# Delta rule: scores from unscaled queries and keys, with the sums of squares as columns that go into beta, the values and the output norm

**Trace summary.** How to read it: one execution, slowest core, us unless ns; L and a number is a source line. 1 busy time by engine, 2 the same in 40 slices (tenths; PEclk the granted TensorE clock), 3 DMA queues, 4 the chain that set the end, 5 groups by cost and what they waited for, 6 DMA issues and landing times.

```text
span 1913.3 us, 27611 instructions
## 1 busy us (share of the span) xinstructions
PE 1895.3 (99%) x10948; PEld 1638.9 (86%) x10948; DVE 1398.8 (73%) x1970; ACT 947.8 (50%) x1409; POOL 344.2 (18%) x543
## 2 busy tenths in 40 slices
PE   8999999999999999999999999999999999999998
PEld 8989999878888999988888888888888888888886
DVE  5686777676989888989989768665465686657675
ACT  6556566654544333444445465554444455544544
POOL 1025344351122222223223200000000000111000
PEclk9999999999999999999999999999999999999999
DMA  7455454555788877777888857755556543544563
GB/s 257 133 167 176 122 172 137 155 160 172 262 274 286 271 257 239 238 261 241 298 284 300 305 200 231 230 181 184 191 173 209 176 131 123 182 151 149 181 229 132
DMA packets 209744, 393.16 MB, mean 205 GB/s; under 512 B 13000, under 2 KB 62448, under 8 KB 208208
## 3 DMA queue, kind: packets, MB, share of 16 engines
q1 hardware_dynamic: 191248, 323.17, 51.6%
q0 software_dynamic: 18224, 68.17, 11.3%
q10 hardware_dynamic: 144, 0.07, 0.0%
HBM read 387.13 MB, written 4.23 MB: 205 GB/s over the span
## 4 chain that ended last, share of the span: by engine, by line
PE 94%; DVE 2%; ACT 2%; issue 1%; DMA 0%; SPq 0%; DVEq 0%; ACTq 0%
PE GB L2152 53%; PE GB L2179 18%; PE GB L2164 9%; PE GB L2167 5%; PE SB L415 1%; PE SB L1723 1%; PE SB L1715 1%; PE SB L819 1%; PE SB L784 1%; PE SB L1822 1%; PE SB L1829 1%; PE SB L1179 1%; ACT WH L2071 1%; DVE WL L2076 0%; DMA xin<-in_x 0%
## 5 line engine op out<-in xcount | busy, mean ns | idle before, releaser
L2076 DVE TENSOR_TENSOR WL<-raw,WH 128x1024 fp32r<-128x1024 f32 x605 | 732.3, 1237 | 197.4 <-ACT WH L2071 196.4
L2071 ACT ACTIVATE WH<-raw 128x1024 fp32r<-128x1024 f32 x605 | 621.7, 1057 | 320.5 <-PE GB L2152 227.1
L2152 PE MATMUL GB<-WH,uHL 128*128 128x512 f32 x1792 | 484.9, 392 | 0.0
L2152 PEld LDWEIGHTS GB<-WH,uHL 128*128 128x128 f32 x1792 | 333.3, 188 | 68.1 <-issue 0.5
L2179 PE MATMUL GB<-uHL,WH 128*128 128x256 f32 x2048 | 294.9, 287 | 1.6 <-DVE uHL L451 1.6
L2152 PE MATMUL GB<-WH,hHL 128*128 128x512 f32 x1024 | 279.5, 395 | 0.0
L2152 PE MATMUL GB<-WL,uHL 128*128 128x512 f32 x896 | 276.0, 389 | 0.0
L2179 PEld LDWEIGHTS GB<-uHL,WH 128*128 128x128 f32 x2048 | 265.6, 192 | 6.2 <-issue 3.4
L2152 PEld LDWEIGHTS GB<-WH,hHL 128*128 128x128 f32 x1024 | 190.6, 188 | 41.1 <-issue 2.7
L1409 DVE SCALAR_TENSOR_TENSOR macc<-wm,csil,macc 128x512 f32<-128x512 f32 x300 | 209.3, 745 | 2.8 <-DMA wm<-in_w_mod 1.7
L2152 PEld LDWEIGHTS GB<-WL,uHL 128*128 128x128 f32 x896 | 168.2, 188 | 35.4
(11 more groups left out here) (403 smaller groups left out, 1968.3 us busy)
## 6 DMA issues: line engine op xcount, KB each, us to landing
raw<-in_w_in SPq DMA_DIRECT2D x512, 512.0 KB, 4.6
raw<-in_w_out SPq DMA_DIRECT2D x96, 512.0 KB, 5.0
wm<-in_w_mod POOLq DMA_DIRECT2D x64, 512.0 KB, 5.5
wm<-in_w_mod POOLq DMA_DIRECT2D x64, 256.0 KB, 4.2
xin<-in_x SPq DMA_DIRECT2D x4, 512.0 KB, 5.7
E<-decay_rows POOLq DMA_DIRECT2D x4, 512.0 KB, 4.2
hres<-in_x POOLq DMA_DIRECT2D x1, 2048.0 KB, 10.8
cin<-in_ctx POOLq DMA_DIRECT2D x1, 2048.0 KB, 11.3
```

The source lines that it names most:

```text
L2071: e.activation(place(s)[0][:, :, :], raw[s % NR][:, :, :], ACT.Copy).then_inc(*wh.inc("WH", s))
L2076: e.tensor_tensor(low[:, :, :], raw[s % NR][:, :, :], f32(high[:, :, :]), sub).then_inc(*wl.inc("WL", s))
L2152: m = e.matmul(banks[j][:, :], x[:, c, 128 * j:128 * j + 128], w[:, k, :], start=i == 0 and k == 0 and n == 0, stop=i == 7 and k == 1 and ...
```

**Old kernel.**

| what | value |
|---|---|
| median of 3 runs | 1913.93 us (1913.25 to 1915.49) |
| span of the profiled execution | 1913.3 us |
| TensorE matmuls busy | 1895.3 us, 99% |
| VectorE busy | 1398.8 us, 73% |
| ScalarE busy | 947.8 us, 50% |
| GpSimd busy | 344.2 us, 18% |
| granted TensorE clock, 60 to 520 us | 1.00 of full speed |
| share of the chain of work that ended last | TensorE 94% |
| TensorE idle until GpSimd's normalised keys (line 796), 60 to 480 us | 0.5 us in all |

**Task.**

```python
qkv = _causal_conv_silu(dn_qkv, dn_conv_w)
dq, dk_, dv_ = jnp.split(qkv, 3, axis=-1)
dq = _l2norm(_heads(dq, DN_HEADS))
dk_ = _l2norm(_heads(dk_, DN_HEADS))
beta = jax.nn.sigmoid(dn_b)
...
kk = jnp.einsum('cbhtd,cbhsd->cbhts', kc, kc)
a_mat = jnp.where(strict, bc[..., :, None] * kk * decay_mat, 0.0)
rhs = jnp.concatenate([vc * bc[..., None], kc * (bc * jnp.exp(gam))[..., None]], axis=-1)
lhs = a_mat + jnp.eye(CHUNK, dtype=a_mat.dtype)
sol = lax.linalg.triangular_solve(lhs, rhs, left_side=True, lower=True, unit_diagonal=True)
qk = jnp.einsum('cbhtd,cbhsd->cbhts', qc, kc) * decay_mat
...
h_b = _rmsnorm(h_b, dn_norm_w)
```

**Modification.** Queries and keys are no longer divided by their norms. For each head and each half of the tokens a column of sums of squares is made, with the squares as stationary operand and one column of ones as the moving one: eight float32 matmuls of one column in place of two of 512. ScalarE adds epsilon and writes 8 columns in place of the logarithms and the exponential. The reciprocal of the keys' sums goes into beta (`kbe`, `knb`), its power by GpSimd (`kinv`) scales the values as ScalarE copies them out of PSUM, four copies of 128 columns in place of one of 512, and the queries' sums go into the epsilon of the output norm. The two GpSimd multiplications of 128x1024 per group are gone. The last four steps of a convolution's plan come earlier.

Left out below are the removal of `colNB`, the renumbering of the gate steps, and most lines of context.

```diff
@@ -113,7 +113,7 @@
 GATES = (7, 8, 10, 12, 13, 14, 15, 16, 19, 23, 24, 25, 26)
-CONVS = (1, 2, 3, 4, 5, 6, 10, 12, 13, 16)
+CONVS = (1, 2, 3, 4, 5, 6, 7.5, 9, 10, 10.5)
@@ -250,6 +249,11 @@
         rq = sb("rq", [128, 4, 2, 4])
+        ssq = sb("ssq", [128, 4, 2, 4])
+        ssk = sb("ssk", [128, 4, 2, 4])
+        kinv = sb("kinv", [128, 4, 2, 4])
+        kbe = sb("kbe", [128, 4, 2, 4])
+        knb = sb("knb", [128, 4, 2, 4])
         power = sb("power", [128, 16])
@@ -556,9 +560,7 @@
             e.wait_ge(*g_dve.at("b1"))
-            e.reciprocal(colBe[:, :, :], colBe[:, :, :]).then_inc(*g_dve.inc("b2"))
-            e.wait_ge(*g_dve.at("b2"))
-            e.tensor_scalar(colNB[:, :, :], colBe[:, :, :], -1.0, None, mul).then_inc(*g_dve.inc("be"))
+            e.reciprocal(colBe[:, :, :], colBe[:, :, :]).then_inc(*g_dve.inc("be"))
@@ -695,7 +697,8 @@
         cv_dve = steps("cv_dve", *[f"{j}{sh}" for j in range(4) for sh in (1, 2, 3)], "dst")
-        l2_pe, l2_act, l2_pool = steps("l2_pe", "s"), steps("l2_act", "sq", "ln0", "ln1", "ex"), steps("l2_pool", "n")
+        l2_pe, l2_act, l2_pool = steps("l2_pe", "s"), steps("l2_act", "sq", "ss"), steps("l2_pool", "f")
+        l2_dve = steps("l2_dve", "i", "b", "n")
         qk_pe, qp_dve = steps("qk_pe", "k1", "k3"), steps("qp_dve", "p0", "p1", "p2", "p3")
@@ -703,7 +706,7 @@
         qs_act = steps("qs_act", *(f"s{i}{h}" for i in range(2) for h in range(4)))
-        qs_pool = steps("qs_pool", "v", "r")
+        qs_pool = steps("qs_pool", "e", "m", "v", "r")
         qd_act = steps("qd_act", "y5", "z5", "y6", "z6", "W")
@@ -736,16 +739,13 @@
                 if m >= 2:
-                    e.wait_ge(*l2_pool.at("n", m - 2))
+                    e.wait_ge(*l2_pe.at("s", m - 2))
                 e.activation(sq[:, :, :], taken(kind, n), ACT.Square).then_inc(*l2_act.inc("sq", m))
...
                 e.wait_ge(*l2_pe.at("s", m))
-                for b in range(2):
-                    e.activation(sq[:, 2 * b:2 * b + 2, :], SB[2 + b][:, :], ACT.Ln,
-                                 bias=eps[:, 0:1]).then_inc(*l2_act.inc(f"ln{b}", m))
-                e.wait_ge(*l2_act.at("ln1", m))
-                e.activation(sq[:, :, :], sq[:, :, :], ACT.Exp, scale=-0.5).then_inc(*l2_act.inc("ex", m))
+                e.activation((ssq, ssk)[kind][:, n, :, :], SB[3][:, 0:8].rearrange("p (i h) -> p i h", i=2), ACT.Identity,
+                             bias=eps[:, 0:1]).then_inc(*l2_act.inc("ss", m))
                 yield
@@ -771,29 +771,42 @@
             yield
+            if kind == 1:
+                yield
+                yield
+                yield
+                e.wait_ge(*l2_act.at("ss", 2 * n + 1))
+                e.wait_ge(*g_dve.at("be"))
+                e.reciprocal(ssk[:, n, :, :], ssk[:, n, :, :]).then_inc(*l2_dve.inc("i", n))
+                e.wait_ge(*l2_dve.at("i", n))
+                e.tensor_tensor(kbe[:, n, :, :], ssk[:, n, :, :], colBe[:, :, 4 * n:4 * n + 4], mul).then_inc(*l2_dve.inc("b", n))
+                e.wait_ge(*l2_dve.at("b", n))
+                e.tensor_scalar(knb[:, n, :, :], kbe[:, n, :, :], -1.0, None, mul).then_inc(*l2_dve.inc("n", n))
+                yield
...
                 m = 2 * n + kind
-                for _ in range(8):
+                for _ in range(7):
                     yield
                 e.wait_ge(*l2_act.at("sq", m))
-                for b in range(2):
-                    claim(e, bank, 2 + b, l2_act.at(f"ln{b}", m))
-                    t = e.matmul(SB[2 + b][:, :], ones[:, :], squares[m % 2][:, 2 * b:2 * b + 2, :], start=True, stop=True,
-                                 skip_group_check=True)
+                claim(e, bank, 3, l2_act.at("ss", m))
+                for i in range(2):
+                    for h in range(4):
+                        t = e.matmul(SB[3][:, 4 * i + h:4 * i + h + 1], squares[m % 2][:, h, 128 * i:128 * i + 128], ones[:, 0:1],
+                                     start=True, stop=True, skip_group_check=True)
                 t.then_inc(*l2_pe.inc("s", m))
...
             n, kind = divmod(r, 3)
-            if kind < 2:
-                m = 2 * n + kind
+            if kind == 1:
                 for _ in range(9):
                     yield
-                e.wait_ge(*l2_act.at("ex", m))
-                e.tensor_tensor(taken(kind, n), taken(kind, n), squares[m % 2][:, :, :], mul).then_inc(*l2_pool.inc("n", m))
+                e.wait_ge(*l2_dve.at("i", n))
+                e.tensor_tensor(kinv[:, n, :, :], ssk[:, n, :, :], power[:, 0:8].rearrange("p (i h) -> p i h", i=2),
+                                ALU.pow).then_inc(*l2_pool.inc("f", n))
                 yield
@@ -812,7 +825,7 @@
                 if h == 0:
-                    e.wait_ge(*l2_pool.at("n", 2 * n + 1))
+                    e.wait_ge(*cv_dve.at("dst", 3 * n + 1))
                 claim(e, bank, SCORE_BANKS[h], qp_dve.at(f"p{h}", n))
@@ -831,10 +844,11 @@
                 if h == 0:
+                    e.wait_ge(*l2_dve.at("n", n))
                     e.wait_ge(*qe_act.at("E", n))
...
                         e.wait_ge(*qd_pe.at("o1", n - 1))
-                nb = [colNB[:, i, 4 * n + h:4 * n + h + 1] for i in range(2)]
+                nb = [knb[:, n, i, h:h + 1] for i in range(2)]
                 for o, s, c, f in ((PT[:, h, 0:256], a[:, 0:256], sc, E[:, h, 0:256]),
@@ -867,9 +881,13 @@
                 e.wait_ge(*qv_pe.at(f"t{i}", n))
-                if i == 0 and n:
-                    e.wait_ge(*qd_dve.at("R", n - 1))
-                e.activation(vt[:, i], SB[1 + i][:, :], ACT.Copy).then_inc(*qv_act.inc(f"v{i}", n))
+                if i == 0:
+                    e.wait_ge(*l2_pool.at("f", n))
+                    if n:
+                        e.wait_ge(*qd_dve.at("R", n - 1))
+                for h in range(4):
+                    a = e.activation(vt[:, i, h], SB[1 + i][:, 128 * h:128 * h + 128], ACT.Copy, scale=kinv[:, n, i, h:h + 1])
+                a.then_inc(*qv_act.inc(f"v{i}", n))
             yield
@@ -998,8 +1016,13 @@
         def norms_pool(e, n):
+            e.wait_ge(*l2_act.at("ss", 2 * n))
+            e.tensor_scalar(ssq[:, n, :, :], ssq[:, n, :, :], 4e-6, None, mul).then_inc(*qs_pool.inc("e", n))
             e.wait_ge(*qs_act.at("s13", n))
-            e.tensor_scalar(rq[:, n, :, :], rq[:, n, :, :], 4.0 / 128, 4e-6, mul, add).then_inc(*qs_pool.inc("v", n))
+            e.tensor_scalar(rq[:, n, :, :], rq[:, n, :, :], 4.0 / 128, None, mul).then_inc(*qs_pool.inc("m", n))
+            e.wait_ge(*qs_pool.at("e", n))
+            e.wait_ge(*qs_pool.at("m", n))
+            e.tensor_tensor(rq[:, n, :, :], rq[:, n, :, :], ssq[:, n, :, :], add).then_inc(*qs_pool.inc("v", n))
             e.wait_ge(*qs_pool.at("v", n))
@@ -1028,7 +1051,7 @@
             yield
-            be = [colBe[:, i, 4 * n:4 * n + 4].unsqueeze(2).to_broadcast([128, 4, 128]) for i in range(2)]
+            be = [kbe[:, n, i, :].unsqueeze(2).to_broadcast([128, 4, 128]) for i in range(2)]
             e.wait_ge(*qd_act.at("W", n))
...
             yield
```

More of the change, by code:

```diff
@@ L237, in hybrid_program @@
         colBe = sb("colBe", [128, 2, 16])
-        colNB = sb("colNB", [128, 2, 16])
         csil = sb("csil", [128, 32])
@@ L462, in hybrid_program @@
         g_act = steps("g_act", "H0", "H1", "t", "gb", "ip", "be", "me", "ml", "A", "E")
-        g_dve = steps("g_dve", "L0", "L1", "rb", "s", "sa", "ma", "b1", "b2", "be", "mb", "mq", "mc", "ms", "mr", "mp", "mo",
+        g_dve = steps("g_dve", "L0", "L1", "rb", "s", "sa", "ma", "b1", "be", "mb", "mq", "mc", "ms", "mr", "mp", "mo",
                       "f", "B", "sp", "na", "g", "rowG", "a", "M", "rowM", "x", "colA", "colEn", "colG")
```

**After the run.** Run time stayed within half a per cent, up by 0.31%.

| | median us | lowest to highest | ratio to before, 95% interval |
|---|---|---|---|
| before | 1913.6 | 1913.25 to 1916.21 | |
| after | 1919.5 | 1918.91 to 1921.71 | 1.0031 (1.002 to 1.0042) |

The account below looks back on a forecast made before the run. TensorE, busy for 99% of the span and in order, was taken as the limit. New passes of 15.4 to 16.8 us, less 13.6, less 0.5, gave 1 to 3 us more: 1915.5 us, between 1909.5 and 1921.

Parts of the forecast that it names:

- the likeliest case: Whole kernel: time stays within 0.2% of before, chance 0.63.
- slack: Where the change acts, ScalarE, VectorE and GpSimd have room beside TensorE, which is busy for 99% of the span.
- the small vector instructions: New VectorE instructions that come with the change: should cost next to nothing.
- the one wait of TensorE to go: TensorE's wait on GpSimd's normalised keys disappears: 0.5 us less.
- the 128 one-column passes: New sums on TensorE, each pass with its own 128x128 weight load: 0.120 to 0.131 us each, 15.4 to 16.8 us.
- the matmuls removed: Eight old blocks of sums on TensorE, each delaying the products by 1.70 us: 13.6 us go away.
- The way to a slower kernel that the forecast named: One-column passes on TensorE don't hide their loads: 24.2 us for 13.6, about 1924 us; slower by over 0.2%, chance 0.22.

**Why the time came within the range, and which step of the forecast failed.**

The forecast was no change that matters, 1 to 3 us more, at 1915.5 us; the kernel took 1919.5 us, 5.9 us more than before (ratio 1.0031, 1.002 to 1.0042). The number lies inside the forecast's range of 1909.5 to 1921 us, but the likeliest case, a move within 0.2%, did not come. That it lies inside is luck: the loss came by a way that the forecast did not have.

**Main cause.** The plan, more than the arithmetic. The change also moved the sums of the squared keys forward in TensorE's program, and TensorE runs in order. In the two profiles the same product of the weights starts 0.07 us later than before just ahead of the first four heads' scores, 5.20 us later just behind them, and the span ends 5.3 us later. With all the new arithmetic kept and only these four heads' keys' sums, with what hangs on them, put back behind the gate transposes, the kernel took 1916.8 us, 2.5 us more than before on the same chip (ratio 1.0016, 1.0006 to 1.0025) in place of 5.9.

**How the order costs time.** In the first group, the sums came to stand ahead of two small transposes of the gates that release a chain of some 18 us through VectorE and, in its second half, ScalarE. The chain starts 1.78 us later and is 0.61 us longer, mostly by three new small instructions. TensorE waits for the end of this chain at the second pair of scores, and it now arrives there sooner, since the sums that it used to do meanwhile are already done: the wait grows from 1.47 to 4.54 us. Before, the sums were work that hid VectorE's lateness. At the later groups the change lost next to nothing: TensorE waits there for VectorE's `U2` for 1.0 us in all, and did so for 1.4 us before.

**The clock doubles the bill.** Behind the 4.54 us wait the granted clock averaged 0.57 over 8 us; the second pair of scores took 4.90 us in place of 2.47, and the products behind it 0.36 us more. With the wait filled by matmuls of ones, the clock stayed at 1.00 and the pair took 2.50 us. The median of that run was still 1919.8 us, with two other falls of the clock in its profile, some 1.4 us each. With the wait filled and 64 columns in each pass neither fall stands in the profile, and the kernel took 1916.95 us, 3.3 us more than before on the same chip. The Trainium skill, "TensorE: Matmul & The Clock Gate", section "HAM oscillation — how this bites in real kernels", says that a long enough wait between bursts of matmuls lets the clock fall, so that the next burst begins at the lower rate; this trace agrees, with 0.57 behind the wait and 1.00 with the wait filled.

**The step that failed.** The forecast said that ScalarE, VectorE and GpSimd have slack there, that the small vector instructions cost next to nothing, and that the one wait of TensorE to go was the 0.5 us on the normalised keys, which it took off the sum. It gave no number for the slack; the only one at hand was VectorE's 73% over the whole kernel. In the stretch in question VectorE was busy for 7.80 of 8 us after the change and 7.11 of 8 us before, and a wait of 1.47 us on VectorE already stood in the trace of before. So the chain through VectorE, not TensorE's own work, set the time there. The 0.5 us were no gain either: with the sums back behind the transposes and no wait for GpSimd, TensorE waited 2.15 us at the second pair, 0.68 us longer than before. The diff's line with the new plan was not followed to what stands behind the moved work.

**The step that held.** The forecast set the 128 one-column passes at 15.4 to 16.8 us, against 13.6 us for the matmuls removed. A block of 16 delays the products by 1.78 us, 14.2 us for eight, so 0.6 us more than before: the sign was right, and the 1.8 to 3.2 us forecast for it were too much. The load does set the pace: with 64 columns in place of one a block took the same 1.81 us. The Trainium skill, "TensorE: Matmul & The Clock Gate", section "LDWEIGHTS (loading the stationary operand)", has a load take its number of columns divided by 1.2, in ns, an estimate of 107 ns for 128 columns; the pace of the blocks here agrees, with 1.78 us for 16 passes, 111 ns each, while the record of one load lasts 192 ns. The way to a slower kernel that the forecast named, loads that don't overlap at 0.189 us a pass, did not happen.

**What stays open.** With the keys' sums of all four groups planned later again, the kernel took 1913.64 us, level with before (ratio 0.9999, 0.9989 to 1.0008). That does not show that the new arithmetic is free: in that run's profile the 1.4 us of waits for `U2` that the kernel before had are gone too, and the clock did not fall ahead of 20 us: a product that starts at 19.60 us in the profile of before, where it fell, starts at 18.13 us. What part such falls have in the medians is not known. With the order alone changed in the old kernel the time rose to 1922.2 us, but there ScalarE's logarithms and table loads moved as well, so it gives no amount for the order.

**What to carry to other kernels.**

Where one engine is the limit and runs in order, moving a piece of its work forward is not free even if the piece gets no longer: look at which instruction behind it releases another engine's chain, and at which wait the piece used to hide. Read the neighbour's slack from the stretch, not from the page's average, and count a wait of the limiting engine that grows by a few us twice where the granted clock falls behind it.

**What the runs showed of the hardware that was not expected.**

- The granted clock also fell where TensorE had no idle time in the profile: in the kernel with the wait filled, behind 16 matmuls of 64x64 and 16 one-column passes in a row, at about 189 and 277 us, each fall costing some 1.4 us. In the profile of the changed kernel itself the same rows stand in the same order, and the clock held (1.00 from 180 to 195 us). The execution with the two falls took 1919.94 us, and the same kernel's runs spread over 5.7 us (1916.64 to 1922.36). With 64 columns in each pass, at the same pace, the clock held there in the one profile, and the runs spread over 2.2 us at 1916.95 us.
- Waits of 2.15 and 2.14 us were followed by a fall of the clock (0.86 from 124 to 136 us, in the profiles of the two runs with the keys' sums put back and nothing filled in), and one of 1.47 us in the kernel before was not (1.00 over the same stretch).
- The same program can start with a fall or without: over 14 to 20 us the granted clock was 0.72 in five of the eight profiles and 1.00 in three, with the same instructions up to there. A product that starts at 18.13 us without the fall started at 19.34 and 19.60 us with it.
